# Early splits of the gated heads, final rows in other memory, and own banks for the third blocks of two stages

**Profiler page.** The page is one execution under the profiler, slowest core; times in us unless marked ns, Lnnn a source line. Parts: engine busy times, 40 slices in busy tenths (PEclk is TensorE's granted clock), DMA queues, the critical chain, the costliest instruction groups (busy, mean ns, idle before and its releaser), DMA issues.

```text
span 2465.7 us, 30380 instructions
## 1 busy us (share of the span) xinstructions
PE 2406.0 (98%) x11030; PEld 1917.9 (78%) x11030; DVE 1280.3 (52%) x1975; ACT 860.1 (35%) x1320; POOL 182.2 (7%) x315
## 2 busy tenths in 40 slices
PE   7999999999899999999999999999999999999998
PEld 4888887776688888888888878888888888766666
DVE  5886334555578873343333355555533333578444
ACT  3222223566442232233222243334422222343343
POOL 1212000000001110000000023330000000100000
PEclk9999999999999999999999999999999999999999
DMA  7899333212148873223333222213233333321211
GB/s 269 268 288 285 108 94 96 75 55 60 52 152 288 285 234 106 84 85 94 94 107 99 86 68 59 60 52 86 86 94 102 94 112 93 73 73 43 65 51 52
DMA packets 420385, 285.27 MB, mean 116 GB/s; under 512 B 22690, under 2 KB 397788, under 8 KB 420304
## 3 DMA queue, kind: packets, MB, share of 16 engines
q1 hardware_dynamic: 397888, 207.64, 29.0%
q0 software_dynamic: 20896, 73.80, 8.9%
q10 hardware_dynamic: 1520, 2.77, 0.3%
HBM read 281.85 MB, written 6.72 MB: 117 GB/s over the span
## 4 chain that ended last, share of the span: by engine, by line
PE 91%; DVE 4%; DMA 1%; ACT 1%; SPq 1%; issue 1%; POOL 0%; ACTq 0%; DVEq 0%; POOLq 0%
PE bank L659 13%; PE bank L661 13%; PE bank L660 13%; PE bank L827 7%; PE bank L829 7%; PE bank L828 6%; PE bank L1420 4%; PE bank L1422 4%; PE bank L1421 4%; PE bank L1447 2%; PE bank L1074 2%; PE bank L694 1%; PE bank L696 1%; PE bank L695 1%; PE bank L1100 1%; PE bank L674 1%
## 5 line engine op out<-in xcount | busy, mean ns | idle before, releaser
L617 DVE TENSOR_TENSOR w_lo<-raw,w_hi 128x1024 fp32r<-128x1024 f32 (+1 forms) x333 | 435.7, 1308 | 433.6 <-ACT w_hi L599 428.9
L599 ACT ACTIVATE w_hi<-raw 128x1024 fp32r<-128x1024 f32 (+1 forms) x333 | 371.8, 1116 | 482.2 <-PE bank L661 242.9
L659 PE MATMUL bank<-h_hi,w_hi 128*128 128x512 f32 x1344 | 523.1, 389 | 2.6 <-DVE w_lo L617 2.6
L660 PE MATMUL bank<-h_lo,w_hi 128*128 128x512 f32 x1344 | 522.8, 389 | 0.0
L661 PE MATMUL bank<-h_hi,w_lo 128*128 128x512 f32 x1344 | 522.8, 389 | 0.0
L659 PEld LDWEIGHTS bank<-h_hi,w_hi 128*128 128x128 f32 x1344 | 252.2, 188 | 55.6 <-DVE w_lo L617 3.5
L661 PEld LDWEIGHTS bank<-h_hi,w_lo 128*128 128x128 f32 x1344 | 252.3, 188 | 52.7
L660 PEld LDWEIGHTS bank<-h_lo,w_hi 128*128 128x128 f32 x1344 | 252.3, 188 | 52.3
L827 PE MATMUL bank<-g_hi,w_hi 128*128 128x512 f32 x704 | 277.8, 395 | 0.0
L829 PE MATMUL bank<-g_hi,w_lo 128*128 128x512 f32 x704 | 276.0, 392 | 0.0
L828 PE MATMUL bank<-g_lo,w_hi 128*128 128x512 f32 x704 | 273.2, 388 | 0.0
(11 more groups left out here) (394 smaller groups left out, 3070.8 us busy)
## 6 DMA issues: line engine op xcount, KB each, us to landing
raw<-in_ffn_w_in SPq DMA_DIRECT2D x176, 512.0 KB, 3.8
ada<-in_ada_w POOLq DMA_DIRECT2D x128, 512.0 KB, 5.2
raw<-in_ffn_w_down SPq DMA_DIRECT2D x64, 704.0 KB, 4.5
raw<-in_hgrn_w_in SPq DMA_DIRECT2D x32, 512.0 KB, 4.0
raw<-in_attn_w_qkv SPq DMA_DIRECT2D x24, 512.0 KB, 3.7
raw<-in_w_in SPq DMA_DIRECT2D x22, 512.0 KB, 3.7
ada_first<-in_ada_w SPq DMA_DIRECT2D x16, 512.0 KB, 10.9
bias_scratch<-bias_lines POOLq DMA_DIRECT2D x14, 320.0 KB, 9.2
```

The source lines that it names most:

```text
L599: line(nc.scalar.activation(w_hi[:, n % 2, 0:k * P], raw[:, n % 4, 0:k * P], ACT.Copy), hi_ready)
L617: line(nc.vector.tensor_tensor(w_lo[:, n % 2, 0:k * P], raw[:, n % 4, 0:k * P], w_hi[:, n % 2, 0:k * P].bitcast(F32), ALU.subtract), lo_ready)
L659: nc.tensor.matmul(out_ap, wh, xh, start=(k == 0), stop=False)
L660: nc.tensor.matmul(out_ap, wh, xl, start=False, stop=False)
```

**Timings so far.**

- median of 3 runs: 2460.03 us (2458.93 to 2464.72)
- the profiled execution: its own time: 2467.28 us
- its span: 2465.7 us
- granted clock of TensorE over the span: 0.987
- TensorE busy: 2406.0 us (98%)
- VectorE busy: 1280.3 us (52%)
- ScalarE busy: 860.1 us (35%)
- GpSimd busy: 182.2 us (7%)
- chain that ended last: TensorE, VectorE: 91%, 4%

**Task.**

```python
def hgrn2(h, w_in, w_o, out_gain, lb):
    q, f, i, g = jnp.split(h @ w_in, [F, 2 * F, 2 * F + D_MODEL], axis=-1)
    ...                                    # gated recurrence over chunks of 64 tokens
    o = rms_norm(o, out_gain) * silu(g)
    return o @ w_o

def second_block(x, norm_g, w_in, ..., w_out, final_norm_g):
    h = rmsnorm(x, norm_g[l])
    p = jnp.einsum('btd,dc->btc', h, w_in[l])
    (gq, gk, gv, gz, ggate, dq, dk, dv, dgate, qi, ki, wi, pu, pgate) = split_cols(p)
    ...
    y_gla = rmsnorm(gla_mixer(...), gla_norm_g[l]) * jax.nn.silu(ggate)   # 4 heads of width 96
    y_dsa = dsa_mixer(...) * jax.nn.silu(dgate)                           # 6 heads, top-k rows
    y_pool = pool_mixer(pu, ...) * jax.nn.silu(pgate)
    y = jnp.concatenate([y_gla, y_dsa, y_pool], axis=-1)
    x = x + jnp.einsum('btc,cd->btd', y, w_out[l])
    return rmsnorm(x, final_norm_g)
```

**Modification.**

`yg_hi` and `yg_lo` are new names for the memory that `z_qi`, `z_ki`, `z_gq`, `z_gk` and part of `z_gv` hold; the four gated heads are split into them, one head every second step from step 99 on, instead of into `h_hi` and `h_lo` from step 112 on. The final rows move from `x_rows` to `out_rows`, behind them. The third block of the HGRN stage is made in bank 7 and that of the last stage in bank 5, with no wait for an eviction. The diff, without the other lines that only rename `x_rows` to `out_rows`:

```diff
@@ -179,6 +179,12 @@
         ph.close()
         ph = ExitStack()
         x_rows = sb("x_rows", [P, TT, D], F32, ph)
+        ph.close()
+        ph = ExitStack()
+        yg_hi = sb("yg_hi", [P, GH, T], F32R, ph)
+        yg_lo = sb("yg_lo", [P, GH, T], F32R, ph)
+        sb("z_gv_end", [P, T], F32, ph)
+        out_rows = sb("out_rows", [P, TT, D], F32, ph)
         ph.close()
         ph = ExitStack()
         sb("x_rows_place", [P, TT, D], F32, ph)
...
@@ -1408,6 +1414,14 @@
                 step(u)
 
 
+
+        def hgrn_bank(b):
+
+            return B[7] if b == 2 else B[b % 2]
+
+        def second_bank(b):
+
+            return B[5] if b == 2 else B[b % 2]
 
         def product_quarter(pe, n, bank, part, waits=None):
 
@@ -1510,12 +1524,12 @@
 
             for s in range(4 * len(HORDER)):
                 b, part = divmod(s, 4)
-                if part == 0 and b >= 2:
+                if part == 0 and b > 2:
                     bank_free(b)
                 if s == 0:
                     product_pair(pe, 4, B)
                 elif b >= 2:
-                    product_quarter(pe, n0 + b, B[b % 2], part)
+                    product_quarter(pe, n0 + b, hgrn_bank(b), part)
                 h, i = core_at(s)
                 if h is not None:
                     core(h, i)
@@ -1554,7 +1568,7 @@
                 act.wait_ge(used, n0 + b + 1)
                 if j:
                     act.wait_ge(vt_ps, j)
-                line(a.activation(hvT[:, :], B[b % 2][:, :], ACT.Copy), v_copied)
+                line(a.activation(hvT[:, :], hgrn_bank(b)[:, :], ACT.Copy), v_copied)
 
             def value_turned(h):
                 act.wait_ge(vt_ps, h + 1)
@@ -1793,6 +1807,8 @@
 
         def y_pair(k):
 
+            if k < GH:
+                return yg_hi[:, k, :], yg_lo[:, k, :]
             return (h_hi[:, k, :], h_lo[:, k, :]) if k < KD else (y8_hi[:, :], y8_lo[:, :])
 
         def y_source(m):
@@ -1802,13 +1818,13 @@
         def y_made(eng, m):
 
             if m < GH:
-                eng.wait_ge(gl_O, m + 1)
+                eng.wait_ge(gl_O, GH)
             else:
                 eng.wait_ge(y_t, M2 + m - GH + 1)
 
         def y_act(act, line, m):
             y_made(act, m)
-            if m == 0:
+            if m == GH:
                 act.wait_ge(used, FIRST["OUT"])
             r = GV if m < GH else P
             line(nc.scalar.activation(y_pair(Y_TILES[m])[0][0:r], y_source(m), ACT.Copy), y_hi)
@@ -1840,6 +1856,8 @@
                 last = nc.tensor.matmul(B[j % 2][:, :], wl, hi[0:r], start=False, stop=(m == 8))
             if ms[-1] == 8:
                 last.then_inc(used, 1)
+
+        Y_AT = LAST - 13
 
         OUT_AT = {1: (0, (0, 1)), 3: (0, (2, 3)), 5: (1, (0, 1)), 7: (1, (2, 3))}
 
@@ -2015,9 +2033,9 @@
                 if s == 0:
                     product_pair(pe, 6, B)
                 elif 2 <= b < len(SECOND):
-                    if part == 0:
+                    if part == 0 and b > 2:
                         pe.wait_ge(epi_free, b - 1)
-                    product_quarter(pe, n0 + b, B[b % 2], part)
+                    product_quarter(pe, n0 + b, second_bank(b), part)
                 if s - LAST in OUT_AT:
                     out_part(pe, *OUT_AT[s - LAST])
                 if s == 10:
@@ -2080,7 +2098,7 @@
                 if kind == "pgate" and t == 0:
                     act.wait_ge(ix_m, 1)
                 dst = z[kind][:, :] if kind == "qi" else z[kind][:, t, :]
-                line(s_.activation(dst, B[b % 2][:, :], ACT.Copy), epi_free)
+                line(s_.activation(dst, second_bank(b)[:, :], ACT.Copy), epi_free)
 
             def value_out(kind, t):
                 act.wait_ge(vt_ps, turned_at((kind, t)))
@@ -2202,9 +2220,8 @@
                         gla_scale(2 * t + (at == 15))
                 if s >= DSA_AT and (s - DSA_AT) % 2 == 0:
                     step((s - DSA_AT) // 2)
-                if s == LAST:
-                    for m in range(4):
-                        y_act(act, line, m)
+                if Y_AT <= s < Y_AT + 2 * GH and (s - Y_AT) % 2 == 0:
+                    y_act(act, line, (s - Y_AT) // 2)
                 if s == DSA_AT + 2 * DH * TT - 1:
                     silu_rest()
                 if s == LAST + 7:
@@ -2410,9 +2427,8 @@
                     step((s - DSA_AT) // 2)
                 if s == DSA_AT + 9:
                     pool_out(1)
-                if s == LAST + 1:
-                    for m in range(4):
-                        y_dve(dve, line, m)
+                if Y_AT < s <= Y_AT + 2 * GH and (s - Y_AT) % 2 == 1:
+                    y_dve(dve, line, (s - Y_AT) // 2)
                 if s == LAST + 5:
                     for t in range(2):
                         pool_gated(t)
@@ -2511,7 +2527,7 @@
                 for half, parts in ((0, 1), (1, 3)):
                     sp.wait_ge(scaled, 3 * (t // 2) + parts)
                     cs = slice(half * T, (half + 1) * T)
-                    sp.dma_start(out[0, t * P:(t + 1) * P, cs], x_rows[:, t, cs]).then_inc(out_done[half], 16)
+                    sp.dma_start(out[0, t * P:(t + 1) * P, cs], out_rows[:, t, cs]).then_inc(out_done[half], 16)
             for half in range(2):
                 sp.wait_ge(out_done[half], 16 * TT)
 
```

More of the change, by code:

```diff
@@ L439, in final_copy_act @@
             act.wait_ge(fin_ps, j + 1)
-            line(nc.scalar.activation(x_rows[:, :, j * P:(j + 1) * P],
+            line(nc.scalar.activation(out_rows[:, :, j * P:(j + 1) * P],
                                       B[2 + j % 2][:, :].rearrange("p (t n) -> p t n", n=P), ACT.Copy), fin_cp)
@@ L461, in final_source @@
                 return B[3 + t % 2][:, t * P:(t + 1) * P]
-            return x_rows[:, t, a * P:b * P]
+            return out_rows[:, t, a * P:b * P]
         def final_act(act, line):
@@ L473, in final_act @@
                 for a, b in FIN:
-                    line(nc.scalar.activation(x_rows[:, t, a * P:b * P], final_source(t, a, b), ACT.Copy,
+                    line(nc.scalar.activation(out_rows[:, t, a * P:b * P], final_source(t, a, b), ACT.Copy,
                                               scale=token_rstd(t)), fin_even)
@@ L488, in final_dve @@
                 for a, b in FIN:
-                    line(nc.vector.tensor_scalar(x_rows[:, t, a * P:b * P], final_source(t, a, b), token_rstd(t), None,
+                    line(nc.vector.tensor_scalar(out_rows[:, t, a * P:b * P], final_source(t, a, b), token_rstd(t), None,
                                                  ALU.mult), fin_odd)
```

**Estimate beforehand.** TensorE was taken to bound the kernel nearly everywhere (98% busy), so its idle places and the clock behind them count. 3.5 + 1.0 + 4.5 = 9.0 us less gives 2451.0 us, range 2447.5 to 2456.5.

**After the run.** Change in run time: -0.36%.

| | before | after |
|---|---|---|
| median of 13 runs each | 2461.31 us | 2454.36 us |
| lowest and highest | 2458.93, 2467.58 | 2449.66, 2458.86 |
| ratio of the runs, 95% interval | | 0.9964 [0.9956, 0.9972] |
| span of the profiled execution | 2465.7 us | 2453.2 us |
| granted clock over that span | 0.987 | 0.991 |

The change makes the kernel faster by 0.36%, 8.9 us by the ratio and 7.0 us by the two medians. The profiled executions differ by 12.5 us, more than the change is worth in the mean. All runs of the table are fast ones; of the eleven runs of the kernel before that stand beside the last three experiments, one took 3421.81 us at a granted clock of 0.653, and the ratios there leave it out.

What follows compares the result with a forecast made beforehand.

Steps and rivals of the forecast that it cites:

- The HGRN stage's third block: HGRN stage: in bank 7 it starts right behind the pair, at 1443.5 instead of 1447.8; 3.5 us counted of 3.9.
- a new gap of 2.2 us: HGRN stage: the fourth block waits 2.2 us for its low weight half, ready at 1451.1 behind the gates' chain.
- the price of the clock: HGRN stage: if the new gap lowers the clock again, about 1.6 us of the 3.9 are lost.
- The last stage's third block: Second input product: an idle of 1.04 us goes, with no clock loss behind it; 1.0 us.
- The gated heads: Last attention rows: early splits remove a 2.65 us wait and 10.2 us at clock 0.52; 4.5 us counted.
- one new wait of 1.2 us: Last attention rows: TensorE waits about 1.2 us for ScalarE's copy behind its SiLU group.
- the 128-row tiles: Output tiles: they start near 2400.1 instead of 2405.46, 5.4 us less, 4.5 counted as the clock may still fall.
- The strongest way to the other side: Attention softmax chain: eight early splits each delay it 0.6 us, costing 4.7 us; 2461 us in all; slower had 0.04.

Runs made afterwards that it cites:

- the last three experiments: Against the changed kernel: fourth HGRN block's weights split early, 2455.68 us; that plus ScalarE's SiLU group two steps later, 2450.51; the changed kernel unaltered, 2456.11.
- the kernel with both gaps closed: Changed kernel with the fourth HGRN block's weights split early and ScalarE's SiLU group two steps later: 2450.51 us beside 2465.05, ratio 0.9944.

**Why the prediction was right, and which of its terms were off.**

The prediction was 2451.0 us (2447.5 to 2456.5), 9.0 us less. Measured were 2454.36 us beside 2461.31, a ratio of 0.9964 [0.9956, 0.9972], or 8.9 us by the ratio and 7.0 by the medians. Of the 3.4 us between 2451.0 and 2454.36, 1.3 is that the kernel before had been timed at 2460.03 in three runs and at 2461.31 in thirteen.

The main cause of the gain is that TensorE's idle ahead of three groups of matmuls went or shrank, as the third blocks no longer wait for a bank nor the gated heads for their splits: 4.33 us became 2.38 in the HGRN stage, 1.04 became none at the third block of the last stage, and 2.65 at the gated heads became 0.59 + 1.71. In idle alone that is 1.95 + 1.04 + 0.35 = 3.3 us, well under half of the 8.9.

The second part is the clock behind the gaps. Before, 3.4 us behind the first gap and 10.2 us behind the third ran at 1.2 GHz; with the change it was none and 6.7 us in one execution, 3.4 us and about 3.4 us in another. Idle and clock together made the three places 6.4 us shorter in the one (3.6 + 1.3 + 2.7 - 1.2) and in the other (2.0 + 1.3 + 2.7 + 0.4), against 9.0 forecast for them. So these traces leave some 2.5 us of the 8.9, or 0.6 of the 7.0 by the medians, without a place, and that the total came within 0.1 us of the forecast is in part luck.

That the clock elsewhere makes up the rest is not shown. In a later set of ten runs before and six with the change the medians of the granted clock over the whole kernel were 0.987 and 0.990, and 0.003 of 2460 us is 7 us, but from two figures each rounded to 2.5 us. The Trainium skill, "TensorE: Matmul & The Clock Gate", in "Part 1: The HAM clock gate", says of the slow matmuls at the start of a kernel that their number varies from run to run. The two traces of the change show such a spread in its last rows, 6.7 and 3.4 us at 1.2 GHz, with 24.0 and 22.5 us for the same instructions.

Point by point:

- **The HGRN stage's third block, 3.5 us forecast.** Forecast was a start right behind the pair, a new gap of 2.2 us ahead of the fourth block for its low weights, and 3.9 us gained, or 1.6 less if the clock fell. Measured: a gap of 2.38 us and 3.6 us gained in one execution at full clock, 2.0 in another where the clock fell for 3.4 us. The mechanism was right and so was the price of the clock, 1.6 us between the two; the weight that 3.5 gives to its fall was small, as it fell behind this gap in two of the four executions that had it.
- **The last stage's third block, 1.0 us forecast.** The idle of 1.04 us ahead of it went, and the stretch around it was 1.3 us shorter in every trace of a kernel with its own bank. With both banks alone the kernel took 2460.32 us beside 2463.68, 0.9988 [0.9979, 0.9997], 3.0 us for both blocks where 4.5 were forecast, inside the interval of 0.7 to 5.2.
- **The gated heads, 4.5 us forecast.** With the early splits alone the kernel took 2459.51 us beside 2463.68, 0.9982 [0.9973, 0.9991], 4.4 us. That agrees with the 4.5, but the traces with the whole change give this place only 1.5 and 3.1 us, and the trace of the early splits alone 4.6, at full clock. Two steps in the forecast were off. It had one new wait of 1.2 us, behind the SiLU group. There were two, 0.59 and 1.71 us, and what waited was the turning of the next row, since ScalarE's copy also frees the bank it is turned into. And the 128-row tiles were to start 5.4 us earlier: they did so by 2.4 us (the 2.65 of the gap less 0.3) in the first trace. The forecast's own terms don't fit here, since 7.5 us (the gap of 2.65 and the slow clock behind it) less a wait of 1.2 is 6.3; 5.4 goes with a wait of 2.1, near the 2.3 measured. What kept the 5.4 from coming was the clock, which still ran at 1.2 GHz for 6.7 us: the stretch from the first 96-row tile to the final transposes took 24.0, 22.5 and 20.9 us in three executions with the same gaps, against 22.8 before.
- **ScalarE's SiLU group as the new wait.** This was named and is shown. Moved two steps later, it took the 1.71 us gap away and the kernel to 2450.57 us beside 2463.68, 0.9951 [0.9937, 0.9964]. Of the 4.3 us by which its last stretch was shorter than in the first trace of the change, 1.2 is the gap; the rest is the clock, which had stayed full in a trace with the old gaps too.
- **The early splits cost nothing.** The strongest way to the other side had them delay the softmax chain to 2461 us. The stretch from the second product of the pooling mixer to the first 96-row tile fell from 92.4 to 89.7 us in all six executions with the early splits, 2.7 us, and the gap that went is 2.65: the eight added operations of 0.62 and 0.68 us cost less than 0.1 us together.
- **What the prediction left out.** The clock in the middle of the last stage, which the change does not touch, moved single executions by up to 4 us: the stretch from the gate matmuls to the second pool product, with gaps of 4.1, 2.1 and 3.4 us in both kernels, took 157.5 us before and 153.6 and 157.6 with the change. Whether the change shifts that clock in the mean, as it moves everything behind it to an earlier time, no run here shows.

Open is how often each stretch falls to half clock; the traces are one for each kernel, two for the change. Open too is why closing the HGRN gap to 0.57 us, which brought its core scores 1.7 us nearer to the pair, moved the median only from 2456.11 to 2455.68 us. Its trace, and that of the kernel with both gaps closed, give 1.7 and 1.6 us back at half clock behind the thin gate matmuls, but two executions don't settle it.

**What to carry to other kernels.**

When a bank's eviction no longer holds a block, look at once for what the next block waits for: here it was the weight split queued behind the same eviction chain, and it kept 2.38 of the 4.33 us. Work that an idle TensorE hid on another engine, like a table load and a group of activations, becomes a wait as soon as TensorE runs ahead; moving it behind the next small copy that frees a bank costs one line. Price a gap by its length, add the stretch at half clock behind it as something that happens in part of the executions, and compare single traces only stretch by stretch.

**What the runs showed of the hardware.**

- The same gap is followed by a slow stretch in one execution and by none in another, with the same instructions around it: the gap of 2.38 us by 3.4 us at 1.2 GHz in two executions and by none in two others; the gap of 1.71 us by 6.7 us, by 3.4 and twice by none; a gap of 2.14 us in the middle of the last stage by 6.8 us at a clock of 0.50 in two executions and by none within 10 us in the six others. The gap of 2.65 us ahead of the 96-row tiles was followed by 10.2 us at half clock in both traces that had it.
- The clock also fell without any idle ahead of it, behind thin matmuls of 16 and 32 rows, to 0.67 and 0.76 over two stretches of 3 us with TensorE busy throughout. That was seen at this place in two executions.
- The switch to the SiLU table cost ScalarE its 1.28 us and no more: the copy before it started at 2380.82 and took 0.36 us, the load ran from 2381.20, and the first SiLU started at 2382.49.
